# Query and key projections of two blocks: the high and low planes of x in one 512-column product, the halves added at eviction

### Which function is being tuned?

```python
hn = rms_norm(h, mix_norm[layer])
qkv = jnp.einsum("bsd,de->bse", hn, w_qkv)     # 1024 -> 3072: 4 groups of (q, k, v), 256 columns each
...
xn = rmsnorm(h, norm_gain)
proj = xn @ w_in                               # the first 1024 columns are aq and ak
qa = rmsnorm(heads(aq), q_norm_gain)
ka = rmsnorm(heads(ak), k_norm_gain)
```

### What was edited?

For the 12 query and key chunks (8 in attention, 4 in mixing), `whi` now meets `xhi` and `xlo` in one product of 512 columns that fills a whole bank, with the two planes in its two halves; the product `wlo`·`xhi` accumulates into the first half. A chunk thus takes two banks of the ring, one for each 128-column half, and VectorE evicts it in three operations: two reductions, each adding the halves of one bank, and one multiplication by `rs` in place, after which both banks are released at once. The bank numbers of both stages are shifted to match. The value chunks and the rest of the mixing chunks keep one bank for a 256-column half pair, or their own form, as before.

```diff
+MORE_BANKS = {"qkv": 8, "mix_in": 4}
...
-    _b += _n * _banks
+    _b += _n * _banks + MORE_BANKS.get(_name, 0)
...
+def qkv_bank(g, q):
+    return STAGES["qkv"][2] + 5 * g + 2 * q
+def mix_bank(c):
+    return STAGES["mix_in"][2] + c + min(c, 4)
...
-        xhi = sb("xhi", [P, DT, S], F32R)
-        xlo = sb("xlo", [P, DT, S], F32R)
+        xboth = sb("xboth", [P, 2, DT, S], F32R)
+        xhi, xlo = xboth[:, 0], xboth[:, 1]
...
+            def columns_both(c, b, m, k, count=None):
...
+                if k == 0:
+                    pe.wait_ge(banks_read, b + m + 1)
+                dst, w0 = bank[(b + m) % 4], k * S + m * P
+                nc.tensor.matmul(dst[:, :].rearrange("p (x n) -> p x n", x=2), whi[:, c % RING, w0:w0 + P],
+                                 xboth[:, :, k, :], start=k == 0, stop=False, skip_group_check=True)
+                last = nc.tensor.matmul(dst[:, 0:S], wlo[:, c % RING, w0:w0 + P], xhi[:, k, :],
+                                        start=False, stop=k == DT - 1, skip_group_check=True)
...
             def first_two(c0, b0, xn):
-                columns_part(c0, b0, xhi, xlo, 0, 4, x_lo, 4 * xn)
+                columns_pairs(c0, b0, 0, 4, 4 * xn)
                 late_transposes(xn, acc_read, 2 * xn)
-                columns_part(c0 + 1, b0 + 1, xhi, xlo, 0, 4, x_lo, 4 * xn)
-                columns_part(c0, b0, xhi, xlo, 4, DT, x_lo, 4 * xn)
-                columns_part(c0 + 1, b0 + 1, xhi, xlo, 4, DT, x_lo, 4 * xn)
+                columns_pairs(c0 + 1, b0 + 2, 0, 4, 4 * xn)
+                columns_pairs(c0, b0, 4, DT, 4 * xn)
+                columns_pairs(c0 + 1, b0 + 2, 4, DT, 4 * xn)
...
-                    elif g or q != 1:
-                        columns(None, c0 + 3 * g + q, b0 + 3 * g + q, xhi, xlo, tok=q == 2,
+                    elif g and q < 2:
+                        columns_wide(c0 + 3 * g + q, qkv_bank(g, q))
+                    elif q == 2:
+                        columns(None, c0 + 3 * g + q, qkv_bank(g, q), xhi, xlo, tok=True,
...
+                elif 1 < c < 4:
+                    columns_wide(c0 + c, mix_bank(c))
...
+            def evacuate_both(c, b, dst, scale=None):
+                dve.wait_ge(chunk_done, c + 5)
+                for m in range(2):
+                    src = bank[(b + m) % 4]
+                    ins = nc.vector.tensor_reduce(out=dst[:, m * S:(m + 1) * S], in_=src[:, :].rearrange("p (x n) -> p n x", x=2),
+                                                  axis=mybir.AxisListType.X, op=ALU.add)
+                link(ins)
+                if scale:
+                    ins = nc.vector.scalar_tensor_tensor(out=dst, in0=dst, scalar=scale, in1=rs[:, :], op0=ALU.mult,
+                                                         op1=ALU.mult)
+                else:
+                    ins = nc.vector.tensor_tensor(dst, dst, rs[:, :], ALU.mult)
+                ins.then_inc(banks_read, 2)
```

More of the change, by code:

```diff
@@ L480, in columns_part, with columns_pairs, columns_wide @@
                     last.then_inc(chunk_done, 1)
+            def columns_both(c, b, m, k, count=None):
+                if m == 0 and k % (DT // 2) == 0:
+                    part_ready(c, k // (DT // 2) + 1)
+                if count is not None and m == 0 and k % 2 == 0:
+                    pe.wait_ge(x_lo, count + k // 2 + 1)
+                if k == 0:
[5 more added lines that the diff above has]
+                                        start=False, stop=k == DT - 1, skip_group_check=True)
+                if m == 1 and k == DT - 1:
+                    last.then_inc(chunk_done, 1)
+            def columns_pairs(c, b, k0, k1, count):
+                for k in range(k0, k1):
+                    for m in range(2):
+                        columns_both(c, b, m, k, count)
+            def columns_wide(c, b):
+                for m in range(2):
+                    for k in range(DT):
+                        columns_both(c, b, m, k)
             def columns_first(c, b, hi, lo, ready, count, k_tiles=DT, cols=S):
@@ L749, in logits @@
             def logits(g):
-                pe.wait_ge(banks_read, b0 + 3 * g + 1 + 5)
+                pe.wait_ge(banks_read, qkv_bank(g, 1) + 1 + 5)
                 for n in HEAD_ORDER:
@@ L780, in weighted_values @@
                 if g == GROUPS - 1:
-                    pe.wait_ge(banks_read, b0 + 3 * g + 2 + 5)
+                    pe.wait_ge(banks_read, qkv_bank(g, 2) + 5)
                 for n in range(4):
@@ L859, in moba_values @@
                     pe.wait_ge(pt_read, 4 * g + n + 1)
-                pe.wait_ge(banks_read, b0 + 6 + 4)
+                pe.wait_ge(banks_read, mix_bank(5) + 5)
                 for n in range(4):
@@ L917, in _ @@
                     half = MIX_WIDE[c][1]
-                    values_wide(c0 + c, b0 + c - half, half)
+                    values_wide(c0 + c, mix_bank(c - half), half)
+                elif 1 < c < 4:
+                    columns_wide(c0 + c, mix_bank(c))
                 elif c > 1:
-                    columns(None, c0 + c, b0 + c, xhi, xlo)
+                    columns(None, c0 + c, mix_bank(c), xhi, xlo)
                 for todo in plan.get(c, ()):
@@ L1390, in sigmoid_to_tmp @@
             def sigmoid_to_tmp(c, src):
-                act.wait_ge(banks_read, b0 + c + 5)
+                act.wait_ge(banks_read, mix_bank(c) + 5)
                 nc.scalar.activation(xg[:, c % 2, :], src, ACT.Sigmoid).then_inc(gate_sig, 1)
             def head_square(kind):
-                act.wait_ge(banks_read, b0 + 2 * kind + 2 + 4)
+                act.wait_ge(banks_read, mix_bank(2 * kind + 1) + 1 + 5)
                 src, dst = ((mq, e_even), (mk, qe))[kind]
@@ L2022, in _ @@
                 for q in range(3):
-                    c, b = c0 + 3 * g + q, b0 + 3 * g + q
+                    c, b = c0 + 3 * g + q, qkv_bank(g, q)
                     if g and q == 0:
@@ L2035, in _ @@
                     if q == 0:
[L2036 to L2039, removed]
+                        evacuate_both(c, b, whole(qa[:, g % 2]), 0.125)
                     if q == 1:
-                        evacuate(None, c, b, whole(ka[:, g % 2]))
+                        evacuate_both(c, b, whole(ka[:, g % 2]))
                     if q == 2:
@@ L2079, in token_values @@
                 for m in range(2):
-                    nc.vector.tensor_scalar(dst[:, m, :], bank[(b0 + c - 1 + m) % 4][:, :], tok(5, m), None, ALU.mult)\
+                    nc.vector.tensor_scalar(dst[:, m, :], bank[(mix_bank(c - 1) + m) % 4][:, :], tok(5, m), None, ALU.mult)\
                         .then_inc(banks_read, 1)
@@ L2205, in _ @@
                 ahead(c0 + c)
-                b = b0 + c
+                b = mix_bank(c)
                 if c == 4:
@@ L2213, in _ @@
                 if c == 8:
-                    read(b0 + 7)
+                    read(mix_bank(7))
                     decay_start()
@@ L2234, in _ @@
                     factor_rows(1)
-                    evacuate(None, c0, b0, pair(mq, 0))
+                    evacuate_both(c0, b0, pair(mq, 0))
                 if c == 5:
@@ L2240, in _ @@
                 if c < 2:
-                    evacuate(None, c0 + c, b, pair(mq, c))
+                    evacuate_both(c0 + c, b, pair(mq, c))
                 elif c < 4:
-                    evacuate(None, c0 + c, b, pair(mk, c - 2))
+                    evacuate_both(c0 + c, b, pair(mk, c - 2))
                 elif c < 6:
```

### What did one profiled run look like?

The page is one execution under the profiler, slowest core; times in us unless marked ns, Lnnn a source line. Parts: engine busy times, 40 slices in busy tenths (PEclk is TensorE's granted clock), DMA queues, the critical chain, the costliest instruction groups (busy, mean ns, idle before and its releaser), DMA issues.

```text
span 838.9 us, 12664 instructions
## 1 busy us (share of the span) xinstructions
PE 831.2 (99%) x5055; PEld 735.8 (88%) x5055; DVE 576.7 (69%) x831; ACT 467.4 (56%) x668; POOL 0.2 (0%) x4
## 2 busy tenths in 40 slices
PE   8999999999999999999999999999999999999998
PEld 8999788888888999998888888888989899999887
DVE  5999776556645577785775566455757789888764
ACT  6887564444544566665754444435654846577432
POOL 0000000000000000000000000000000000000000
PEclk9999999999999999999999999999999999999999
DMA  8954696665564564335676655555554364344521
GB/s 282 304 194 128 230 284 215 197 192 183 177 201 152 162 189 152 133 121 159 198 221 200 188 180 183 200 182 174 175 175 141 114 199 130 126 148 138 188 77 51
DMA packets 122302, 147.64 MB, mean 176 GB/s; under 512 B 6227, under 2 KB 97156, under 8 KB 122116
## 3 DMA queue, kind: packets, MB, share of 16 engines
q1 hardware_dynamic: 120868, 145.10, 54.1%
q10 hardware_dynamic: 1376, 1.72, 0.6%
HBM read 145.74 MB, written 2.63 MB: 177 GB/s over the span
## 4 chain that ended last, share of the span: by engine, by line
PE 93%; DVE 4%; ACT 2%; DMA 1%; issue 1%; SPq 0%; ACTq 0%; DVEq 0%
PE bank L511 18%; PE bank L513 18%; PE bank L512 18%; PE bank L453 9%; PE bank L454 8%; PE bank L455 8%; PE bank L896 2%; DVE wlo L1569 1%; PE bank L688 1%; PE bank L535 1%; PE bank L460 1%; PE bank L461 1%; PE bank L462 1%; DMA h<-in_x 1%; PE bank L760 1%; DVE a_probs L2096 1%
## 5 line engine op out<-in xcount | busy, mean ns | idle before, releaser
L1569 DVE TENSOR_TENSOR wlo<-raw,whi 128x1024 fp32r<-128x1024 f32 (+1 forms) x268 | 313.9, 1211 | 98.9 <-ACT whi L1037 98.3
L1037 ACT ACTIVATE whi<-raw 128x1024 fp32r<-128x1024 f32 (+1 forms) x262 | 261.0, 1047 | 164.8 <-PE bank L513 111.7
L453 PE MATMUL bank<-xhi,whi 128*128 128x256 f32 x576 | 165.2, 287 | 0.5 <-DVEq L1699 0.3
L455 PE MATMUL bank<-xhi,wlo 128*128 128x256 f32 x576 | 162.9, 283 | 0.0
L454 PE MATMUL bank<-xlo,whi 128*128 128x256 f32 x576 | 162.9, 283 | 0.0
L511 PE MATMUL bank<-whi,xhi 128*128 128x512 f32 x408 | 162.1, 397 | 0.4
L513 PE MATMUL bank<-whi,xlo 128*128 128x512 f32 x408 | 159.2, 390 | 0.0
L512 PE MATMUL bank<-wlo,xhi 128*128 128x512 f32 x408 | 158.9, 390 | 0.0
L453 PEld LDWEIGHTS bank<-xhi,whi 128*128 128x128 f32 x576 | 110.3, 192 | 2.3 <-ACT whi L1037 0.6
L454 PEld LDWEIGHTS bank<-xlo,whi 128*128 128x128 f32 x576 | 110.4, 192 | 0.2
L455 PEld LDWEIGHTS bank<-xhi,wlo 128*128 128x128 f32 x576 | 110.3, 192 | 0.0
(11 more groups left out here) (324 smaller groups left out, 1116.7 us busy)
## 6 DMA issues: line engine op xcount, KB each, us to landing
raw<-in_ffn_w_in SPq DMA_DIRECT2D x176, 256.0 KB, 3.6
raw<-in_w_in SPq DMA_DIRECT2D x48, 512.0 KB, 4.6
raw<-in_ffn_w_out SPq DMA_DIRECT2D x44, 512.0 KB, 4.2
raw<-in_attn_w_qkv SPq DMA_DIRECT2D x24, 512.0 KB, 4.5
raw<-in_lru_w_in SPq DMA_DIRECT2D x14, 512.0 KB, 5.6
raw<-in_lru_w_out SPq DMA_DIRECT2D x8, 512.0 KB, 4.4
raw<-in_attn_w_o SPq DMA_DIRECT2D x8, 512.0 KB, 3.9
raw<-in_w_out SPq DMA_DIRECT2D x8, 512.0 KB, 4.2
```

Of the source, the lines that this page charges most:

```text
L453: nc.tensor.matmul(dst, wh, hi, start=start, stop=False, skip_group_check=shared)
L455: return nc.tensor.matmul(dst, wl, hi, start=False, stop=stop, skip_group_check=shared)
L1037: nc.scalar.activation(whi[:, c % RING, part], raw[:, c % RAWS, part], ACT.Copy).then_inc(hi_done, 1)
L1569: nc.vector.tensor_tensor(wlo[:, c % RING, part], raw[:, c % RAWS, part], whi[:, c % RING, part].bitcast(F32), ALU.subtract).then_inc(lo_d ...
```

### How long did it take before?

| what | value |
|---|---|
| median of 3 runs | 840.7 us (840.56 to 840.72) |
| the profiled execution's own time | 840.83 us |
| its span in the profile | 838.9 us |
| TensorE (PE) matmul busy | 831.2 us, 99% |
| TensorE weight load (PEld) busy | 735.8 us, 88% |
| VectorE (DVE) busy | 576.7 us, 69% |
| ScalarE (ACT) busy | 467.4 us, 56% |
| chain that ended last: PE / DVE / ACT / DMA | 93% / 4% / 2% / 1% |
| longest listed wait of a TensorE line, on rs (L1680) | 1.0 us, once |
| granted TensorE clock, mean | 0.999 |

### What did the forecast say?

TensorE was taken to bound both stages; from 840.7 us, 2.5 saved by wide products, 3.0 added for a stall in each stage and 0.3 for attention steps gave 844.5 us, expected between 841.7 and 847.2.

### Did it help?

The edit cost 0.96% of the run time.

The change makes the kernel slower: 848.79 us (848.25 to 849.32) against 840.71 us (840.56 to 840.75), a ratio of 1.0096 with a 95% interval of 1.0084 to 1.0109, or 8.1 us. The profiled execution took 848.25 us by itself and has a span of 846.4 us, 7.5 us more than before.

What follows compares the result with a forecast made beforehand.

Steps and rivals of the forecast that it cites:

- The direction: Whole kernel: slower by 0.45%, with chance 0.81 for slower, 0.13 for within 0.2%, 0.06 for faster by over 0.2%.
- the two waits: Start of attention and mixing stages: the third chunk waits for the first one's banks and starts 3.0 us late in each.
- The estimate of 1.9 us for the three eviction steps: First query eviction on VectorE: three operations take 1.9 us, by the old one's 0.61 to 0.69; banks released after the last.
- The prediction's way to the other side: Later in the stages: waits give both 3.0 us stalls back, leaving 838.2 us; faster by over 0.2% had chance 0.06.
- 840.7 - 2.5 + 3.0 + 3.0 + 0.3: Whole kernel: time before, minus the wide products' saving, plus a stall in each stage, plus the attention-step allowance; 844.5 us.
- the saving: Query and key chunks of both stages: one wide product for two narrow saves 0.013 us, 192 pairs about 2.5 us.
- the allowance: Attention steps of the groups: 0.3 us added, with VectorE about one chunk behind at most in later chunks.

### Why was the prediction wrong?

The kernel is slower because TensorE, the engine that sets the end, stands still twice for 3 us and then runs at half its clock for another 3 us each time. It stands still because the first two chunks of a stage now hold all four banks of the ring, and VectorE releases the first two of these only once it has the norm factor, which TensorE makes behind both chunks. The medians of the experiments split the 8.1 us: with the first chunk's banks released before the norm factor, and so with neither wait, the kernel took 839.10 us, 1.6 us less than before; with the waits left but filled by unrelated products it took 845.41 us, 6.3 us more than that; the change as it is took 848.79 us, another 3.4 us. -1.6 + 6.3 + 3.4 = 8.1 us. The profiled execution of the changed kernel, 848.25 us, is one of its shorter ones and shows 2.7 of the 3.4 us: 1.49 in the value chunk, 1.25 in the mixing chunks.

The direction and the two waits: right. The prediction took it that the first two chunks now fill the ring, so that the third must wait for an eviction which waits for the norm factor, 3.0 us in either stage. The trace has waits of 3.0 and 3.1 us on just those evictions, and 6.3 us between the runs with and without them. The estimate of 1.9 us for the three eviction steps was good: two reductions 1.29 us, the multiplication 0.69, 2.1 us from the first start to the last end. That the value chunk started at 298.69, where 298.7 was forecast, is in part chance: the eviction began 0.29 us earlier than before (296.46 in place of 296.75) and took 0.2 us longer than estimated. The prediction's way to the other side, that later waits would swallow the two new ones, did not come about: the shift of 7.59 us behind the mixing chunks is still 7.5 us at the end.

The step that failed is the sum "840.7 - 2.5 + 3.0 + 3.0 + 0.3", which has no term for the clock. It prices a standstill of TensorE by its own length, and everything behind it at the spacing of the trace before, 0.120 and 0.227 us. Behind each standstill the granted clock was at 1.2 GHz for 3.1 to 3.3 us, in which 256-column products stood 0.21 us apart; the first value chunk took 7.41 us in place of 5.92, and the two mixing chunks 12.64 us where the same two took 11.39 at full clock, with the waits filled. Filling the standstill with products that nobody needs brought the clock back to 1.00 and took 3.4 us off the median. Adding this one term to the forecast of 844.5 gives 847.9. Of the other 0.9 us, 0.6 is the saving, which less the allowance was put at 2.5 - 0.3 = 2.2 us and came to 1.6, and 0.3 is the waits, 6.3 us in place of 6.0. The Trainium skill describes the two levels in "TensorE: Matmul & The Clock Gate", Part 1, "What's actually happening": the array's clock is 1.2 GHz in its idle state and 2.4 GHz in its busy state. This case's trace agrees: 0.50 behind the standstills, 1.00 in the other stretches that were read. In the section "Wait — 56ns, not 53.3ns?" of the same page the Trainium skill puts the spacing at the low clock at the number of columns over 1.2 GHz, for 256 columns an estimate of 0.213 us by that page of the Trainium skill; the trace has 0.21.

The saving: too high. 0.013 us for each of 192 pairs, 2.5 us in all, were counted; with no wait left, all 12 wide chunks bring 1.6 us net of the allowance, and eight wide chunks alone bring 1.6 us as well (839.08, with the first two chunks of each stage narrow). The size for one pair holds: in the changed kernel the query and key chunks of a later attention group save 0.40 us together (11.61 to 11.21), where 32 x 0.013 = 0.42 were forecast. The shortfall is spread. With the banks released early the interleaved chunks of the attention stage, from the first product to the broadcast, took 12.32 us (12.43 before), those of the mixing stage 12.01 (12.37), the first of the three later groups 11.41 (11.62), and the third and fourth mixing chunk 11.39 (11.59); the first value chunk, which the change leaves in its old form, took 6.02 (5.92). So some pairs save only half of the 0.013 us or less; why is open.

The allowance of 0.3 us for the attention steps of the later groups: right in size. The step that multiplies weights and values took about 1.60 us in each of the three groups, 1.50 before; that the evictions are what lengthens it is not shown.

### What carries over to other kernels?

A wait of 3 us in a dense TensorE stream cost more than its length here: look at the granted clock of the stretch behind such a wait, and add what half speed costs there, 1.5 and 1.25 us behind the two waits in the profiled execution. Short waits did not show this: from 620 to 840 us, with waits of 0.4 and 0.2 us, the granted clock was 1.00. Waits between 0.4 and 3 us were not measured. Before an accumulator takes two buffers of a ring in place of one, find the place where the ring is full and see what the first release waits for; here it was a factor that the reduction did not need, and moving the reduction ahead of it was worth 9.7 us. A merged product whose columns stay the same saved at most 0.013 us a pair here.

### What did the runs show of the hardware?

The clock does not have to be low when TensorE resumes: after a standstill of 3.00 us it ran 1.4 us at 2.4 GHz and then 3.3 us at 1.2 GHz, while after one of 3.14 us it was low from the first product on. The changed kernel's four runs lie in two pairs, 848.25 and 848.34 at a mean clock of 0.996, 849.23 and 849.32 at 0.994; with the waits filled all lie within 0.35 us. This suggests that the price of the two standstills together differs by 1 us from run to run; only the execution of 848.25 us was profiled, so which standstill varies is open.
